# When a weight tile is loaded: one or five on the way in the sample cores of a hybrid decoder step

## The chip, the cores and the metric

One program runs on the 8 cores of a Trainium2 chip. A scalar input tells each core its role: the even cores (0, 2, 4, 6) run the prompt program, the odd cores (1, 3, 5, 7) the sample program. Cores 0 and 1, 2 and 3, and so on are neighbours. The metric is the device time of the slowest core in microseconds, as the median of several runs; the profile shows one execution, with a trace of every core. Cores 0 to 3 and 4 to 7 form the two dies.

## The reference

One inference step of a hybrid decoder trunk in float32: a state-space (Mamba-2) layer, then an attention layer over a compressed, paged cache of keys and values. It takes one prompt of 256 tokens with 16 meta tokens before it, and 8 sequences that each decode 4 new tokens with 1,024 tokens behind them. What matters here is the state-space layer of the decoding sequences:

```python
def mamba_layer(x, conv_prev, s_prev, ...):
    h = rmsnorm(x, norm_g)
    proj = h @ w_in                       # 2048 x 10304
    z, xbc, dt_raw = split(proj)
    xbc, conv_new = causal_conv(xbc, conv_prev, conv_w, conv_b)
    ... state update and output y (4096 wide) ...
    y = y * silu(z), normalized by group, * gate_norm
    return x + y @ w_out, conv_new, s     # w_out: 4096 x 2048
# later, for the attention layer:
def key_inv_rms(rows, w_uk):              # for the cached rows, page by page
    kn = einsum('...kl,lhd->...khd', rows[..., :512], w_uk)
    ss = sum(kn * kn, -1) + sum(rows[..., 512:] ** 2, -1)[..., None]
    return rsqrt(ss / 192 + eps)
```

## The kernel before

Every sample core has 2 of the 8 sequences, so 8 tokens. Its matmuls have only 8 rows of use (padded to 32), so each weight is read once from HBM, in tiles of 128 rows; most of them are 128 x 2,048 floats, 1,024 KB. The class `Stream` numbers all tiles of the program in one list: 4 of `w_uk` (0 to 3), 80 of the input projection (4 to 83; 5 rounds over 2,048 columns with 16 tiles each, called `in`), 32 of the output projection (84 to 115, `out`), 4 of `w_kv_a` (116 to 119), then the attention weights.

The tiles go through a ring of `RING = 5` buffers. SyncE issues the loads in the order of the list; ahead of the load of tile i it waits until tile i - 5 has been used (`load`, L1885 to L1896, calls `wait_used`), so up to five tiles are loaded or ready ahead of TensorE. TensorE adds to the semaphore `used` with the last matmul of each tile. `wait_used(n)` waits until the first n tiles have been used.

The sample program has three stages, one after the other. In `sample_in_stage` TensorE goes through the 80 input tiles: it waits for the tile, runs four matmuls of 32 rows (one for each quarter of 512 columns, L2132), and from the seventh tile on a part of the key norms of the cached pages: 12 matmuls of 128 x 512 (`key_norms`, by way of `mm3`, L103 to L105), 64 such parts in all. ScalarE squares their results, VectorE and ScalarE split the pages in high and low parts for them. GpSimd gathers the pages at the start. The last ten input tiles have no key norms. SyncE issues the loads of tiles 84 to 88 at the end of this stage. `sample_ssm_stage` does the convolution and the state update; its loads and stores of state (L2237 to L2246), 1,024 KB each, are issued by SyncE too. `sample_attention_part` begins with the 32 tiles of the output projection, four matmuls each (L2497), then runs the attention weights through the same ring, and gathers the cached rows by GpSimd.

A prompt core runs another program: its TensorE multiplies units of 1,024 KB weights (`p_raw`), split in high and low parts, with 272 columns of tokens, until about 780 us; a unit is loaded when the one before has been split, two buffers in turn. Then `prompt_tail` does the attention layer for a quarter of the prompt, with the weights in a ring of seven tiles (`t_slab`).

Of the kernel before, what the change touches and what calls it, by code (L numbers as in the profile page):

```python
# [19 lines left out]
KT = D_MODEL // P  # L20
# [171 lines left out]
class Entry:  # L192
# [19 lines left out]
    def load(self, sp):  # L212
        m, d = self.m, self.d

        def x(n):
            sp.dma_start(m["x"][:, 4 * n:4 * n + 4, :], d["x"][:, 4 * n:4 * n + 4, :]).then_inc(self.x_in[n], 16)

        def first(n):
            sp.dma_start(m["raw0"][:, HALVES[n]], d["a_units"][0][:, HALVES[n]]).then_inc(self.first_in[n], 16)
        x(0)  # L220
        sp.dma_start(m["norms"][:], d["norms"]).then_inc(self.gains_in, 16)
        first(0)
        x(1)
        first(1)
        x(2)
        x(3)
        sp.dma_start(m["raw1"][:], d["a_units"][1]).then_inc(self.second_in, 16)
        sp.dma_start(m["narrow"][:], d["narrow"]).then_inc(self.narrow_in, 16)
        for name in ("ones", "eps"):
            sp.dma_start(m[name][:], d[name]).then_inc(self.ones_in, 16)  # L230
        for dst, src in self.small:
            sp.dma_start(dst, src).then_inc(self.small_in, 16)
# [1624 lines left out]

S_SEQ, S_TOK, ROWS, QUARTERS = 2, 8, 32, 4
RING, SLOT = 5, 2560
S_PAGES = S_SEQ * 8  # L1860
IN_ROUNDS = 5
SPLIT = 4
# [11 lines left out]
class Stream:  # L1874
# [10 lines left out]
    def load(self, sp, i):  # L1885

        if i >= len(self.slabs):
            return
        if i >= RING:
            self.wait_used(sp, i - RING + 1)  # L1890
        src, parts = self.slabs[i]
        cols = int(np.prod(src.shape[1:]))
        dst = self.tile(i)[:, 0:cols]
        if parts:
            dst = dst.rearrange("p (a n) -> p a n", a=parts)
        sp.dma_start(dst, src).then_inc(self.landed[i % RING], 16)  # L1896
# [33 lines left out]
def sample_memory(nc):  # L1930
# [3 lines left out]
    def put(name, shape, dtype=F32, at=None):  # L1934
        m[name] = (at or s)("s_" + name, shape, dtype)
    put("ring", [P, RING, SLOT])
    put("pt", [P, S_PAGES, CHUNK])
    put("pk", [HD, S_PAGES, P])
    for name in SAMPLE_SQUARES:
# [3 lines left out]
    put("selh", [MLA_HEADS, 64])  # L1943
    put("table", [P, S_PAGES], I32)
    for name in ("idx", "idx_r"):
        put(name, [P, S_PAGES], I32)
    put("page_f", [P, S_PAGES])
    put("idx_f", [P, S_PAGES])
    put("ss_past", [P, S_PAGES, MLA_HEADS])
# [1067 lines left out]
```

## Time and profile before

| | |
|---|---|
| median of 3 runs | 1081.31 us (1074.86 to 1084.0) |
| profiled execution | 1072.97 us |
| its longest span (core 0) | 1071.3 us |
| spans of the prompt cores 0, 2, 4, 6 | 1071.3, 1042.5, 1029.1, 1038.4 us |
| spans of the sample cores 1, 3, 5, 7 | 765.6, 766.8, 779.8, 766.5 us |
| core 0: TensorE busy, DMA engines, rate | 92% of the span, 55%, 180 GB/s |
| core 1: bytes moved, rate | 204.50 MB, 267 GB/s |

The profile of the slowest core is that of a prompt core; a view of a sample core is one of core 1 or 5. In the rows, a time in front is the start in us from the beginning of the core's span, the number after it a duration in us. PE is TensorE's matmuls, PEld its weight loads, SPq an instruction that SyncE issues, DVE VectorE, ACT ScalarE, POOL GpSimd. L1896 is a line of the kernel. "x8" counts records: a float32 matmul leaves two, so x8 is one group of four matmuls. What stands in brackets is the engine's idle time before and what ended it.

### The profile page before, as it was taken

Reading aid. Unit: us, or ns where it says so; the run is one execution under the profiler, and the core shown is the slowest. Engines: PE = TensorE matmul, PEld = TensorE weight load, DVE = VectorE, ACT = ScalarE, POOL = GpSimd, SP = SyncE. Lnnn points to the kernel's source line nnn. Section 1 sums busy time; section 2 is a strip of 40 time slices with the busy share of each in tenths; the row PEclk is TensorE's granted clock in tenths of the full one; section 3 lists DMA queues with packets and bytes.
Section 4 is the critical chain, followed back from the end, with each engine's and each line's share of the span. In section 5 each row is a group of like instructions: output and inputs, shape, how many; then the busy total and the mean of one; then the engine's idle time right before and its main releaser. Section 6 shows DMA issues by size and latency. Waiting matters only on the chain. (4 is left out here: it accounts for less than half of the span.)

```text
span 1071.3 us, 17644 instructions; the slowest of 8 cores (765.6 to 1071.3 us)
## 1 busy us (share of the span) xinstructions
PE 989.9 (92%) x7238; PEld 856.8 (80%) x7238; DVE 561.3 (52%) x866; ACT 529.7 (49%) x930; POOL 584.8 (55%) x242
## 2 busy tenths in 40 slices
PE   5999999999999999999999999998889895578996
PEld 5999989999999999899989989997678561236442
DVE  6771765286358618743962676287858220025300
ACT  7466566454555746555565556457545220026410
POOL 0777766776777677667758766774457330011000
PEclk9999999999999999999999999999989897889999
DMA  7357455554557455546665664546554697525382
GB/s 280 114 179 216 166 180 173 187 178 157 194 179 178 152 184 178 148 150 182 179 163 167 169 178 143 186 158 178 178 184 154 251 330 255 176 83 178 126 301 74
DMA packets 36886, 192.52 MB, mean 180 GB/s; under 512 B 6256, under 2 KB 7472, under 8 KB 16064
## 3 DMA queue, kind: packets, MB, share of 16 engines
q1 hardware_dynamic: 36800, 191.34, 55.0%
q8 instruction: 58, 0.95, 0.4%
q14 instruction: 28, 0.23, 0.1%
HBM read 187.93 MB, written 3.39 MB: 179 GB/s over the span
## 5 line engine op out<-in xcount | busy, mean ns | idle before, releaser
L547 POOL TENSOR_TENSOR p_w_lo<-p_raw,p_w_hi 128x1024 fp32r<-128x1024 f32 x214 | 525.9, 2480 | 254.6 <-ACT p_w_hi L685 227.2
L103 PE MATMUL bank<-p_h_hi,p_w_hi 128*128 128x272 f32 x1280 | 376.1, 294 | 14.9 <-DVE p_w_lo L284 11.4
L105 PE MATMUL bank<-p_h_hi,p_w_lo 128*128 128x272 f32 x1280 | 371.0, 290 | 0.0
L104 PE MATMUL bank<-p_h_lo,p_w_hi 128*128 128x272 f32 x1280 | 368.9, 288 | 0.0
L685 ACT ACTIVATE p_w_hi<-p_raw 128x1024 fp32r<-128x1024 f32 x214 | 214.6, 1050 | 222.5 <-PE bank L105 182.2
L103 PEld LDWEIGHTS bank<-p_h_hi,p_w_hi 128*128 128x128 f32 x1280 | 241.4, 189 | 16.9 <-DVE p_w_lo L284 11.7
L104 PEld LDWEIGHTS bank<-p_h_lo,p_w_hi 128*128 128x128 f32 x1280 | 242.0, 189 | 0.3
L105 PEld LDWEIGHTS bank<-p_h_hi,p_w_lo 128*128 128x128 f32 x1280 | 241.3, 189 | 0.0
L854 DVE SCALAR_TENSOR_TENSOR p_cacc<-p_cbuf,p_conv_w,p_cacc 128x272 f32<-128x272 f32 x144 | 157.7, 1095 | 18.1 <-ACT p_cacc L694 14.7
L103 PE MATMUL bank<-p_y_hi,p_w_hi 128*128 128x272 f32 x448 | 132.9, 297 | 5.2 <-DVE p_x L847 5.2
L105 PE MATMUL bank<-p_y_hi,p_w_lo 128*128 128x272 f32 x448 | 130.2, 291 | 0.0
L104 PE MATMUL bank<-p_y_lo,p_w_hi 128*128 128x272 f32 x448 | 129.7, 290 | 0.0
L1239 POOL TENSOR_TENSOR p_w_lo<-p_raw,p_w_hi 128x1024 fp32r<-128x1024 f32 x22 | 54.0, 2477 | 126.1 <-ACT p_w_hi L1540 126.1
L103 PEld LDWEIGHTS bank<-p_y_hi,p_w_hi 128*128 128x128 f32 x448 | 85.2, 190 | 12.1 <-DVE p_x L847 5.7
L835 DVE TENSOR_TENSOR p_gate<-bank,p_rs 128x272 f32<-128x272 f32 x32 | 14.1, 441 | 151.3 <-PE bank L105 151.3
L847 DVE TENSOR_TENSOR p_x<-p_x,bank 128x272 f32<-128x272 f32 x112 | 48.7, 435 | 81.3 <-PE bank L105 81.1
L104 PEld LDWEIGHTS bank<-p_y_lo,p_w_hi 128*128 128x128 f32 x448 | 85.5, 191 | 0.0
L105 PEld LDWEIGHTS bank<-p_y_hi,p_w_lo 128*128 128x128 f32 x448 | 85.3, 190 | 0.0
L907 DVE TENSOR_TENSOR p_y<-p_y,p_gate 128x272 f32<-128x272 f32 x32 | 63.5, 2003 | 0.6
L732 ACT ACTIVATE p_dec<-p_cumb,p_cum_n 128x272 f32<-128x272 f32 x174 | 58.7, 400 | 0.1
L1354 PE MATMUL bank<-t_slab,t_hb 128*64 128x512 f32 x128 | 36.2, 708 | 22.3 <-DMA t_slab<-in_b_w_in 22.3
L1354 PEld LDWEIGHTS bank<-t_slab,t_hb 128*64 128x64 f32 x128 | 9.3, 157 | 44.4 <-DMA t_slab<-in_b_w_in 28.7
(251 smaller groups left out, 1235.9 us busy)
## 6 DMA issues: line engine op xcount, KB each, us to landing
p_raw<-in_a_units SPq DMA_DIRECT2D x111, 1024.0 KB, 5.7
t_slab<-in_b_w_in SPq DMA_DIRECT2D x20, 1024.0 KB, 14.0
t_slab<-in_b_w_out SPq DMA_DIRECT2D x16, 1024.0 KB, 9.7
p_cumb<-cum_rows SPq DMA_DIRECT2D x30, 272.0 KB, 6.8
t_slab<-in_q_units SPq DMA_DIRECT2D x6, 1024.0 KB, 39.4
p_raw<-in_kva_units SPq DMA_DIRECT2D x5, 1024.0 KB, 4.9
p_raw<-in_uk_units SPq DMA_DIRECT2D x4, 1024.0 KB, 24.5
t_w_uv<-in_w_uv SPq DMA_DIRECT2D x4, 1024.0 KB, 9.7
```

Source lines behind the costliest of these rows:

```text
L103: nc.tensor.matmul(out, a[0], b[0], start=start, stop=False)
L104: nc.tensor.matmul(out, a[0], b[1], start=False, stop=False)
L105: return nc.tensor.matmul(out, a[1], b[0], start=False, stop=stop)
L547: nc.gpsimd.tensor_tensor(w_lo[u % 2][:, c], raw[u % 2][:, c], w_hi[u % 2][:, c].bitcast(F32), ALU.subtract).then_inc(lo_done, 1)
L685: nc.scalar.activation(w_hi[u % 2][:, c], raw[u % 2][:, c], ACT.Copy).then_inc(hi_done, 1)
L732: last = nc.scalar.activation(dc[0:n, PAIR_AT[t]:PAIR_AT[t + 1]], cum_at(g, p)[0:n, e % 2, TILE_AT[t]:TOK], ACT.Relu, bias=m["cum_n"][0:n, ...
L835: nc.vector.tensor_tensor(gate[g % 2][:, k, :], src[:, 0:TOK], rs[:], ALU.mult).then_inc(in_out, 1)
L847: nc.vector.tensor_tensor(x[:, c, :], x[:, c, :], DENSE[at["o", g, c] % 2][:, 0:TOK], ALU.add).then_inc(out_out.sem, 1)
L854: ins = nc.vector.scalar_tensor_tensor(acc, buf[:, t:t + CO], m["conv_w"][:, g, k, t:t + 1], acc, op0=ALU.mult, op1=ALU.add)
L907: nc.vector.tensor_tensor(y[:, p, :], y[:, p, :], gate[g % 2][:, p, :], ALU.mult).then_inc(y_gated.sem, 1)
L1239: nc.gpsimd.tensor_tensor(w_lo[n % 2][:, c], raw[n % 2][:, c], w_hi[n % 2][:, c].bitcast(F32), ALU.subtract).then_inc(lo_done, 1)
L1354: last = nc.tensor.matmul(GATE[c][group(g), :], m["hb"][:, k, :], slab[i % RING_N][:, at:at + 512], start=k == 0, stop=k == KT - 1)
```

## The change

A list of tile numbers, `ALONE`, is added: tiles 9 to 83 and 89 to 115. The load of a tile in it waits until all tiles before it have been used (`i - 1 + 1`), where it waited for tile i - 5. The loads, their order, their buffers and all other instructions remain. Tiles 4 to 8 and 84 to 88, the first five of both projections, and everything after tile 115 keep the old wait. The prompt program does not use `Stream`.

```diff
@@ -1857,6 +1857,9 @@
 
 S_SEQ, S_TOK, ROWS, QUARTERS = 2, 8, 32, 4
 RING, SLOT = 5, 2560
+
+OUT_AT = 4 + 5 * KT
+ALONE = range(4 + RING, OUT_AT), range(OUT_AT + RING, OUT_AT + 2 * KT)
 S_PAGES = S_SEQ * 8
 IN_ROUNDS = 5
 SPLIT = 4
@@ -1887,7 +1890,7 @@
         if i >= len(self.slabs):
             return
         if i >= RING:
-            self.wait_used(sp, i - RING + 1)
+            self.wait_used(sp, i - (1 if any(i in r for r in ALONE) else RING) + 1)
         src, parts = self.slabs[i]
         cols = int(np.prod(src.shape[1:]))
         dst = self.tile(i)[:, 0:cols]
```

## Rows read from the trace of the kernel before

**Rows 1.** Span and mean granted TensorE clock of each core.

```profile
core 0: 1071.3 us, clock 0.972
core 1: 765.6 us, clock 0.839
...
core 5: 779.8 us, clock 0.830
```

**Rows 2.** Core 0, stretches: busy us (x instructions), granted clock, DMA share, GB/s.

```profile
50.00:100.00 50.00, 48.28 (x384) 47.54 (x382) 26.12 (x46) 27.22 (x37) 37.61 (x16) 1.00 0.66 202
600.00:700.00 100.00, 99.64 (x779) 94.65 (x778) 59.86 (x89) 55.51 (x96) 70.87 (x29) 1.00 0.54 164
840.00:860.00 20.00, 20.00 (x144) 14.03 (x141) 0.74 (x4) 3.53 (x7) 7.53 (x4) 0.98 0.92 341
```

**Rows 3.** SyncE of core 1, who waited for whom: us, times, longest.

```profile
SPq L1896 <- PE bank L2132: 270.1, 80, 4.4
SPq L1896 <- PE bank L2497: 99.4, 47, 5.7
```

**Rows 4.** Core 5, order of time: start us, us, engine, line, operation.

```profile
59.99 1.94 PE L2132 MATMUL bank<-s_ring,s_hT 128*32 128x512 f32 x8 [1.76 <-DMA s_ring<-in_a_w_in]
...
335.96 1.06 PE L2132 MATMUL bank<-s_ring,s_hT 128*32 128x512 f32 x8 [2.71 <-DMA s_ring<-in_a_w_in]
337.09 12.28 SPq L1896 DMA_DIRECT2D s_ring<-in_a_w_out  x5
...
347.05 1.94 PE L2132 MATMUL bank<-s_ring,s_hT 128*32 128x512 f32 x8 [0.71 <-DMA s_ring<-in_a_w_in]
...
433.51 5.96 PE L2497 MATMUL bank<-s_ring,s_yT 128*32 128x512 f32 x40 [2.85 <-PEq L2823]
...
510.66 1.50 PE L2497 MATMUL bank<-s_ring,s_yT 128*32 128x512 f32 x8 [0.60 <-DMA s_ring<-in_a_w_out]
```

**Rows 5.** Core 1, order of time: two neighbouring weight tiles.

```profile
74.13 1.07 PE L2132 MATMUL bank<-s_ring,s_hT 128*32 128x512 f32 x8
...
78.08 1.07 PE L2132 MATMUL bank<-s_ring,s_hT 128*32 128x512 f32 x8
```

**Rows 6.** Core 1, order of time: single state loads and their matmuls.

```profile
388.70 0.34 SPq L2246 DMA_DIRECT2D s_state<-in_s_state  x1
...
393.62 1.93 PE L2298 MATMUL bank<-s_state,s_cb 128*32 128x512 f32 x8 [1.54 <-DMA s_state<-in_s_state]
...
397.65 0.34 SPq L2246 DMA_DIRECT2D s_state<-in_s_state  x1
...
403.41 1.94 PE L2298 MATMUL bank<-s_state,s_cb 128*32 128x512 f32 x8 [0.86 <-DMA s_state<-in_s_state]
```

**Rows 7.** DMA issues (cores 1, 3, 0, 0): count, KB, median us to landing.

```profile
s_ring<-in_a_w_in SPq DMA_DIRECT2D x60, 1024.0 KB, 5.7
...
s_state<-in_s_state SPq DMA_DIRECT2D x1, 1024.0 KB, 7.1
...
p_raw<-in_a_units SPq DMA_DIRECT2D x9, 1024.0 KB, 4.9
...
p_raw<-in_a_units SPq DMA_DIRECT2D x11, 1024.0 KB, 6.0
```

**Rows 8.** Core 1, stretches: the same columns as the table of core 0.

```profile
440.00:490.00 50.00, 30.96 (x164) 3.63 (x160) 0.00 (x0) 0.00 (x0) 0.00 (x0) 0.74 1.01 418
545.00:575.00 30.00, 18.12 (x99) 3.84 (x100) 0.75 (x1) 2.26 (x6) 0.00 (x0) 1.00 1.01 420
550.00:560.00 10.00, 6.44 (x36) 1.27 (x31) 0.00 (x0) 0.00 (x0) 0.00 (x0) 1.00 1.01 425
```

**Rows 9.** Core 0, the stretch of the last row above.

```profile
550.00:560.00 10.00, 9.75 (x80) 9.47 (x79) 5.99 (x12) 4.73 (x9) 4.74 (x2) 1.00 0.58 207
```

**Rows 10.** Core 0, chain that ended last: start us, us, what.

```profile
881.04 32.71 DMA t_slab<-in_b_w_in
...
915.77 37.80 DMA t_slab<-in_q_units
```

## The prediction

> **What bounds the kernel now.** I read the spans first: prompt core 0 ends last, at 1071.3 us, and the slowest sample core, core 5, is done at 779.8 [rows 1]. So the changed program has 291.5 us to spare before it sets the time. Then the stretches of core 0: TensorE is busy 99.64 us of 100 at the full clock as late as 600 to 700 us [rows 2]; a prompt core's loads are hidden there, and easing the neighbour's traffic can give it nothing. The stretches between 100 and 700 look alike. Only 50 to 100 us (1.7 us idle) and the tail after 700 are open, and by the tail the sample cores have nearly finished. The whole question is therefore how much longer a sample core gets, and whether that exceeds 291.5 us.
>
> For that I read a sample core in order of time. In the input projection it uses a weight tile every 78.08 - 74.13 = 3.95 us: four matmuls of 1.07 together, then 2.88 for the key norm of one page quarter [rows 5]. A tile takes 5.7 us from issue to landing [rows 7], longer than that period, and TensorE nevertheless does not wait, because up to five tiles are on the way or ready. SyncE is what waits: 80 times for the input matmuls, 47 times for those of the out projection [rows 3]. That queue of tiles is what the change takes away.
>
> **The change, part by part.** Tiles 9 to 83 (75 loads of the input projection) and 89 to 115 (27 of the out projection) are issued only when every earlier tile has been used. No instruction is added or removed; the constants in 102 waits of SyncE change. Behind such a wait on SyncE's queue stand only the next loads, and at the end of the input stage the small loads of the state stage; behind each late load TensorE stands, in program order, with ScalarE's squares and VectorE's page splits behind TensorE.
>
> The new period is a closed loop: matmuls of the tile, issue, landing, matmuls of the next. From the last matmul to the issue it takes 337.09 - (335.96 + 1.06) = 0.07 us [rows 4]. The key norm, 2.88, runs inside the load and costs nothing; if loads were faster than 2.88 it would be the bound instead.
>
> The landing time of a load with nothing else queued on its core is the number that decides, and the kernel shows few. The state loads: 393.62 - 388.70 = 4.9 and 403.41 - 397.65 = 5.8 from issue to first matmul [rows 6], one of core 3 took 7.1 [rows 7]. Prompt cores, which load one unit at a time, show 4.9 while the sample core beside them is quiet and 6.0 while it streams [rows 7, 8]. The sample core's neighbour draws 164 to 202 GB/s up to 700 us [rows 2], between quiet and streaming, so I take 5.4 and keep 4.9 and 6.0 as ends.
>
> (The Trainium skill, "DMA: Bandwidth & Descriptors", section "Anatomy of one DMA", fits a transfer, for descriptors made by GpSimd, as about 2.0 us fixed plus bytes at 436 GB/s; an estimate from it is 4.4 us for this tile. No load of 1,024 KB in the rows above is that quick. By it the sum below would be some 102 us less, and nothing would change.)
>
> The clock. Four matmuls take 1.07 us at the full clock and 1.94 at 1.2 GHz [rows 4, 5]. In the new loop of the input projection TensorE is busy 3.95 of 6.54 us, 60%. The nearest row is 545 to 575 us of core 1, busy 18.12 of 30, also 60%, with a granted clock of 1.00 [rows 8]; against it stands 440 to 490, where four matmuls in each 2.5 us (43% at the full clock) left it at 0.74. I take the full clock where a key norm is in the loop (65 tiles) and 1.2 GHz where none is (the last 10 tiles and all 27 of the out projection, 16% busy).
>
> The sum, on core 5:
> Input projection. The fifth tile ends at 59.99 + 1.94 = 61.93 in both kernels, as all tiles up to 8 load as before. Then 65 x (1.07 + 0.07 + 5.4 = 6.54) = 425.1 and 10 x (1.94 + 0.07 + 5.4 = 7.41) = 74.1: the end comes at 561.1 instead of 347.05 + 1.94 = 348.99 [rows 4]. **+212.1 us.**
> State stage, 348.99 to 433.51: unchanged. The tiles 84 to 88 are issued next to the last input tile and stand ahead of the small loads as they do now.
> Out projection. Five tiles are in the ring and take 5.96 as now; then 27 x 7.41 = 200.1: 206.0 instead of 510.66 + 1.50 - 433.51 = 78.65 [rows 4]. **+127.4 us.**
> After it: 779.8 - 512.16 = 267.6 us of attention, with the same loads. The four tiles of the next weight are now all issued behind the last single load, and one of them, 1,152 KB, can land before the out projection ends: at 418 GB/s [rows 8] that is -2.8 us. The bandwidth works the other way. This burst moves from 512 us to 851, where the neighbour draws 341 GB/s [rows 2] instead of some 200; 420 + 341 = 761 exceeds the highest sum that I found on cores 0 and 1, 425 + 207 = 632 [rows 8, 9]. If 632 were a ceiling, the sample core would get 291 instead of 420 for the 50 us or so of the neighbour's peak and lose 50 x 129 / 291 = 22 us; if not, none. The row of 632 shows the sample core undiminished, so I stay in the lower part, +7.
> (The Trainium skill, "HBM Reference", section "Specifications (TRN2)", gives a pair of cores some 716 GB/s; an estimate from it is that 45 GB/s would be missing, 6 us. No row before shows such a pair.)
>
> 779.8 + 212.1 + 127.4 - 2.8 + 7 = 1123.5 us for core 5, above core 0's 1071.3. The profiled execution took 1.7 us more than its longest span, so the time is **1125 us**. The median of the runs before, 1081.31, lies 0.8% over that execution; it is set by prompt cores, so I don't scale the sum by it. Against 1081.31 it is 4% slower. Each 0.1 us of landing time moves it by 10.2 us.
>
> **The rivals.**
> *Short landings: the sample cores still finish first.* With 4.9 us, the lower end, the sum falls by 102 x 0.5 = 51 to 1072.5, level with core 0. At and below 4.9 the prompt cores decide again: not slower. For it speaks the 4.9 of a quiet neighbour [rows 7]; against it the 5.7 of the same loads now, and the three state loads. The prompt cores' own time then has a mechanism too: core 0's chain waits 32.7 and 37.8 us for tiles at 881 and 915 us [rows 10], where the sample core's burst would now fall. If the sample core kept 418 of 632, 214 instead of 341 GB/s would be left to it for the 49 us from 851 to 900, and 49 x (1 - 214/341) = 18 us go onto that chain. So 1073 to 1091. (The fit of the Trainium skill, "DMA: Bandwidth & Descriptors", would lead here too.)
> *The clock falls in the input loop.* At 1.2 GHz matmuls and key norm take 1.94 + 5.76 = 7.70 us, more than the landing: 65 x (7.70 - 6.54) = +75, so 1200 us. The 60% at clock 1.00 [rows 8] speaks against it, but there the idle gaps were shorter than the 2.6 us here.
> *A lighter stream frees the prompt cores.* The most that it can give before 700 us is their idle time, 1.7 + 6 x 0.36 = 3.9 us [rows 2], and after 766 the sample cores are silent before and loud afterwards. 1069 us at best, if the sample cores also stay below that; over 1% is out of reach except by chance of a run.
> *It does not do what it says.* If only one load were in flight already, nothing would change; a landing of 5.7 at a period of 3.95 [rows 5, 7] means 1.4 in flight, and up to five while TensorE is behind. I give that nothing of its own.
>
> **How the numbers follow.** Forecast 0.63; fallen clock 0.15; short landings 0.19 (0.15 of it within 1%, 0.03 slower, 0.01 faster); freed prompt cores 0.03 (0.02 faster, 0.01 the same). Three runs of the kernel spread over 0.85%, so about 1% is what can be told from no change. Slower by over 1%: 0.63 + 0.15 + 0.03 = 0.81; within 1%: 0.16; faster: 0.03. The forecast's own range takes landings of 5.1 to 6.0 us, 1094 to 1186. The range goes down to the short landings, 1073, and leaves the upper half of the fallen clock out: 1073 to 1186.
>
> **What would show it.** The slowest core should be an odd one, near 1123 us, and the page then shows a sample core. Input tiles: one every 6.5 us, landing median near 5.4, DMA rate of a sample core about 160 GB/s until 560 us, granted clock near 1.00 to 500 us. Out projection: 206 us, a tile every 7.4, clock near 0.5. Attention as long as now within some 10 us. The prompt cores: unchanged up to 700 us; their tile waits between 850 and 925 us no shorter. I am wrong if landings come out under 5 us, if the clock halves in the input loop, or if the pair of cores slow each other in the burst by more than 22 us.

## The result, and the profile after

The changed kernel takes **1161.8 us** (median of 4 runs, 1158.83 to 1166.75), beside 1078.09 for the kernel before (4 runs, 1066.52 to 1084.0): ratio **1.0856**, interval 1.0753 to 1.0958. It is 8.6% slower. Ratios, intervals and the times of the experiments below leave out runs in which one die was over 1% longer at a lower granted clock and runs over 1.5% above the fastest of their kernel on that chip, so this ratio is 1162.3 to 1070.7, the means of what is left (all four runs, and 1074.86 and 1066.52), where the two medians stand at 1.078. The forecast was 1125; the direction and the kind of core that decides are as forecast, and the profiled execution (1166.75 us, longest span 1165.0) is 41.5 us longer on core 5 than the sum said.

The spans of the kernel after, the same view as [rows 1]:

```profile
core 0: 1050.9 us, clock 0.951
core 1: 1144.6 us, clock 0.745
core 2: 1042.8 us, clock 0.973
core 3: 1152.8 us, clock 0.739
core 4: 1029.0 us, clock 0.987
core 5: 1165.0 us, clock 0.757
core 6: 1040.4 us, clock 0.977
core 7: 1144.7 us, clock 0.764
```

All four sample cores (odd) now end after all four prompt cores. The second thing to see there stands in no branch of the forecast: core 0 ends at 1050.9 and not at 1071.3.

Core 5 in order of time, the lines that answer to [rows 4]; the three added lines move L2132 to L2135 and L2497 to L2500:

```profile
83.24 6.12 PE L2135 MATMUL bank<-s_ring,s_hT 128*32 128x512 f32 x38
...
333.91 1.06 PE L2135 MATMUL bank<-s_ring,s_hT 128*32 128x512 f32 x8 [2.91 <-DMA s_ring<-in_a_w_in]
335.04 7.04 SPq L1899 DMA_DIRECT2D s_ring<-in_a_w_in  x2
340.62 1.06 PE L2135 MATMUL bank<-s_ring,s_hT 128*32 128x512 f32 x8 [2.68 <-DMA s_ring<-in_a_w_in]
...
599.39 1.94 PE L2135 MATMUL bank<-s_ring,s_hT 128*32 128x512 f32 x8 [5.08 <-DMA s_ring<-in_a_w_in]
...
687.45 6.09 PE L2500 MATMUL bank<-s_ring,s_yT 128*32 128x512 f32 x40 [2.85 <-PEq L2826]
...
888.66 1.93 PE L2500 MATMUL bank<-s_ring,s_yT 128*32 128x512 f32 x8 [6.49 <-DMA s_ring<-in_a_w_out]
896.75 1.94 PE L2500 MATMUL bank<-s_ring,s_yT 128*32 128x512 f32 x8 [6.16 <-DMA s_ring<-in_a_w_out]
```

The closed loop can be read off one turn of it: matmuls until 333.91 + 1.06 = 334.97, issue at 335.04 (0.07 later, as before), next matmuls at 340.62, so 5.58 us from issue to matmul and 6.71 for the turn, where [rows 5] had 3.95. TensorE now waits for nearly every tile. The groups of core 5, first before, then after (their columns: busy us, mean ns, then the idle time before and what ended it):

```profile
L2132 PE MATMUL bank<-s_ring,s_hT 128*32 128x512 f32 x640 | 95.6, 672 | 21.8 <-DMA s_ring<-in_a_w_in 13.1 <-issue 8.7
L2497 PE MATMUL bank<-s_ring,s_yT 128*32 128x512 f32 x256 | 51.7, 907 | 29.8 <-DMA s_ring<-in_a_w_out 27.0 <-PEq L2823 2.9
```

```profile
L2135 PE MATMUL bank<-s_ring,s_hT 128*32 128x512 f32 x640 | 105.6, 743 | 194.4 <-DMA s_ring<-in_a_w_in 194.4
L2500 PE MATMUL bank<-s_ring,s_yT 128*32 128x512 f32 x256 | 58.3, 1015 | 155.7 <-DMA s_ring<-in_a_w_out 152.9
```

Its idle time ahead of the tiles went from 21.8 to 194.4 us and from 29.8 to 155.7. On SyncE the waits are longer too (core 1, the view of [rows 3]: 270.1 became 505.0, 99.4 became 219.4; the second line also serves later weights, so its 47 and now 43 waits are not all of the out projection):

```profile
SPq L1899 <- PE bank L2135: 505.0, 76, 15.9
SPq L1899 <- PE bank L2500: 219.4, 43, 8.2
```

The stretches of core 5, columns as in [rows 8]. The granted clock is the first number behind the five engines, the last is GB/s:

```profile
250.00:350.00 100.00, 64.28 (x295) 36.91 (x296) 2.77 (x4) 18.67 (x117) 0.00 (x0) 0.93 0.45 149
450.00:560.00 110.00, 68.56 (x292) 36.67 (x292) 2.13 (x3) 15.91 (x106) 0.00 (x0) 0.80 0.46 155
760.00:860.00 100.00, 25.16 (x104) 2.63 (x104) 0.00 (x0) 0.00 (x0) 0.00 (x0) 0.50 0.41 136
900.00:1000.00 100.00, 48.50 (x253) 12.72 (x257) 5.84 (x20) 13.19 (x23) 14.91 (x16) 0.76 0.97 340
```

The input loop moves 149 to 155 GB/s at 62 to 64% busy; the out projection runs at half the clock; behind 900 us, where the old wait holds, loads move 340 GB/s.

From such lines of time each sample core's program can be cut at four points: end of the fifth input tile, end of the last one, start and end of the out projection. In us:

| | start to 5th tile | input, 75 tiles | state | out | rest | span |
|---|---|---|---|---|---|---|
| before, core 1 | 62.3 | 281.3 | 82.6 | 77.8 | 261.6 | 765.6 |
| before, core 5 | 61.9 | 287.1 | 84.5 | 78.7 | 267.6 | 779.8 |
| forecast, core 5 | 61.9 | 499.2 | 84.5 | 206.0 | 271.8 | 1123.5 |
| after, core 5 | 89.4 | 512.0 | 86.1 | 211.2 | 266.3 | 1165.0 |
| after, core 1 | 63.3 | 517.1 | 87.4 | 202.8 | 273.9 | 1144.6 |
| after, core 3 | 61.9 | 517.1 | 85.2 | 203.1 | 285.5 | 1152.8 |
| after, core 7 | 61.9 | 519.6 | 82.8 | 204.9 | 275.6 | 1144.7 |

Almost all of the difference stands in the two columns that the change touches: 517.1 - 281.3 = 235.8 and 202.8 - 77.8 = 125.0 on core 1, of 379.0 in all.

### The profile page after: what moved, and what is told of

It reads as the page before. It is cut to its first block and busy times, and to the rows that moved or that the text cites. A ratio compares the mean times of both kernels' runs of the same rounds, so it can differ in the third digit from the quotient of the medians.

```text
span 1165.0 us, 7242 instructions; the slowest of 8 cores (1029.0 to 1165.0 us)
## 1 busy us (share of the span) xinstructions
PE 598.7 (51%) x2908; PEld 271.9 (23%) x2908; DVE 95.9 (8%) x190; ACT 146.1 (13%) x637; POOL 50.5 (4%) x52
## 5 line engine op out<-in xcount | busy, mean ns | idle before, releaser
L2135 PE MATMUL bank<-s_ring,s_hT 128*32 128x512 f32 x640 | 105.6, 743 | 194.4 <-DMA s_ring<-in_a_w_in 194.4
L2500 PE MATMUL bank<-s_ring,s_yT 128*32 128x512 f32 x256 | 58.3, 1015 | 155.7 <-DMA s_ring<-in_a_w_out 152.9
L103 PE MATMUL bank<-s_uk_hi,s_a_hi 128*128 128x512 f32 x256 | 120.4, 470 | 0.0
L2156 ACT ACTIVATE s_sq<-bank 128x128 f32<-128x128 f32 x256 | 67.4, 278 | 365.7 <-PE bank L105 365.7
L104 PE MATMUL bank<-s_uk_lo,s_a_hi 128*128 128x512 f32 x256 | 111.3, 435 | 0.0
L105 PE MATMUL bank<-s_uk_hi,s_a_lo 128*128 128x512 f32 x256 | 110.1, 430 | 0.0
L103 PEld LDWEIGHTS bank<-s_uk_hi,s_a_hi 128*128 128x128 f32 x256 | 55.8, 218 | 74.8 <-issue 60.8
L2135 PEld LDWEIGHTS bank<-s_ring,s_hT 128*32 128x32 f32 x640 | 14.6, 117 | 242.4 <-DMA s_ring<-in_a_w_in 231.0
L104 PEld LDWEIGHTS bank<-s_uk_lo,s_a_hi 128*128 128x128 f32 x256 | 55.7, 218 | 10.3
L105 PEld LDWEIGHTS bank<-s_uk_hi,s_a_lo 128*128 128x128 f32 x256 | 54.8, 214 | 13.8
L2500 PEld LDWEIGHTS bank<-s_ring,s_yT 128*32 128x32 f32 x256 | 7.0, 140 | 205.7 <-DMA s_ring<-in_a_w_out 198.9
L2156 ACT ACTIVATION_READ_ACCUMULATOR s_sq<-bank 128x1 f32 x256 | 52.9, 207 | 0.0
L2500 PE MATMUL bank<-s_ring,s_ogT 128*32 128x512 f32 x128 | 24.6, 861 | 12.6 <-DMA s_ring<-in_b_w_out 11.9
L2309 PE MATMUL bank<-s_xe,s_b_of 32*128 32x512 f32 x32 | 20.8, 1046 | 7.3 <-DVE s_state L2440 7.2
```

The source lines that it names most:

```text
L103: nc.tensor.matmul(out, a[0], b[0], start=start, stop=False)
L104: nc.tensor.matmul(out, a[0], b[1], start=False, stop=False)
L105: return nc.tensor.matmul(out, a[1], b[0], start=False, stop=stop)
L2135: last = nc.tensor.matmul(ROUND[n % 2][quarter(j), :], m["hT"][:, k, :], stream.tile(i)[:, chunk(j)], start=k == 0, stop=k == KT - 1)
L2156: last = nc.scalar.activation(m["sq"][:, it % 2, h * P:(h + 1) * P], KN[it % 4][:, h * P:(h + 1) * P], ACT.Square, accum_out=m["ss_past"][ ...
L2309: nc.tensor.matmul(psum[u % 2][:, :], m["b_of"][quarter(j), b, n, :], m["xe"][quarter(j), n, :], start=True, stop=True).then_inc(signal["u ...
```

## The experiments

Two questions. The first is the sum: is the lengthening a closed loop of one load per tile, whose two halves add up, and whose length is set by the landing time? The theory says yes; the rivals are that the halves disturb each other (the clock, the neighbour) and that the landing time is the chip's own and has nothing to do with the neighbour. The second came with the result: why do the **prompt** cores end earlier, some 1030 to 1050 us, when their program is untouched? Three readings: (B1) the neighbour's loads in the tail help, or at least don't harm; (B2) it matters that the neighbouring core's program is still running, whatever it does; (B3) the end of the neighbour's program is itself a disturbance, which lasts for a while. In the expectations theory B is that sample cores still at work in the tail are what helps, and B1 to B3 are its readings; theory A is that the lighter stream ahead of the tail shortens the waits in it, theory N that the gain is chance.

The kernel before ran beside each experiment on the same chip. On the first chip (the first four experiments to be run: both halves, two in flight, 48 loads) one run of it counts, at 1049.43 us; on the second 1046.89 and 1054.3; on the third five, 1065.76 to 1081.66. The kernel before spreads that much, and much of it comes out below as waits in the tail.

### One half at a time

```diff
-ALONE = range(4 + RING, OUT_AT), range(OUT_AT + RING, OUT_AT + 2 * KT)
+ALONE = (range(4 + RING, OUT_AT),)
```

> One half of the change: only the 75 input tiles (9 to 83) load one at a time, the out projection keeps five on the way. If the two halves add up, a sample core gets the input part of the measured lengthening alone, 580.5 - 343.7 = 237 us on core 1, so about 1003 us for core 1 and 1015 to 1025 for the slowest sample core. The prompt cores then set the time. In the changed kernel they ended at 1029 to 1051 us, where the kernel before had 1029 to 1071 in its profile. Theory A (a lighter stream of the sample cores before 780 us shortens the prompt cores' waits for tiles in their tail): about 1040 us. Theory B (what helps the prompt cores is that the sample cores still run in their tail): about 1040 too. Theory N (their gain is chance of the runs): as the kernel before, 1070 to 1084.

Measured: 1037.92 us median of 4 (1033.66 to 1043.43). Spans of the sample cores 1, 3, 5, 7: 1010.8, 1007.5, 988.7, 988.3; prompt cores 1027.5 to 1031.9. Input stage 502.5 to 517.2 us, out projection 76.0 to 79.7 as before.

```diff
-ALONE = range(4 + RING, OUT_AT), range(OUT_AT + RING, OUT_AT + 2 * KT)
+ALONE = (range(OUT_AT + RING, OUT_AT + 2 * KT),)
```

> The other half: only the 27 tiles of the out projection load one at a time. Measured with both halves: 202.8 us for the out projection instead of 77.9 on core 1, +125. So core 1 near 891 us, the slowest sample core near 905. The time is that of the prompt cores. Theory A: little gain, as the input stage streams as before: 1060 to 1075. Theory B: sample cores run up to 905 us, half of the stretch 840 to 955 in which the prompt cores waited: about 1055. Theory N: 1070 to 1084.

Measured: 1041.15 us median of 5 (1038.27 to 1050.98). Sample cores 898.5, 914.5, 893.1, 897.3; prompt cores 1031.1 to 1049.3. Input stage 280.0 to 282.3, out projection 198.0 to 200.1. The time is below what either theory had put it at (A 1060 to 1075, B 1055).

What follows: each stage is lengthened by itself and leaves the other alone. By stage, on cores 1, 3, 5 and 7, the input half adds 233, 235, 215 and 220 us to the input projection, where both together add 236, 235, 225 and 237; the out half adds 120, 122, 120 and 123 us to the out projection, where both add 125, 126, 132 and 127. So the halves add up to the whole but for 8 and 3 us on cores 1 and 3 and 22 on cores 5 and 7. It also shows that either half by itself ends under the prompt cores, and both together don't. Neither half is slower than the kernel before.

### Two loads in flight

```diff
-            self.wait_used(sp, i - (1 if any(i in r for r in ALONE) else RING) + 1)
+            self.wait_used(sp, i - (2 if any(i in r for r in ALONE) else RING) + 1)
```

> Two loads on the way instead of one, in both projections. By the loop of the prediction a tile then costs half of 5.5 + 0.07 + matmuls: 3.3 us in the input projection, under the 3.95 that TensorE needs anyway, so nothing; 3.8 in the out projection instead of 2.5 to 2.9, some +27 x 1.1 = 30 us. Sample cores 795 to 815 us. The prompt cores set the time. Theory A: the input stage keeps its rate, so 1065 to 1080; theory B: sample cores end 30 us later, 1065 to 1080; theory N: 1070 to 1084. If the loop is wrong (a load does not overlap with the next one), the sample cores would be far above 815.

Measured: 1058.58, 1059.56 and 1062.42 us. Sample cores 824.7, 824.7, 820.1, 818.0. Input stage 298 to 310 us, out projection 108 to 112. The out projection is a plain check of the loop: (110.6 - 6) / 27 = 3.87 us a tile on core 1, about half of the (202.8 - 6) / 27 = 7.29 with one in flight. In the input stage the second load brings the period nearly back to the 3.95 that TensorE needs, but not all the way, which I had expected: the stage is 14 to 29 us longer than before, and the sample cores end 3 to 10 us behind the 795 to 815. Against the whole change, core 1 gets back 202.8 - 110.6 = 92 of its 125 us in the out projection, and 517.1 - 310.5 = 207 of 236 in the input stage. The prompt cores ended at 1056.6 to 1060.8, later than in both halves: the sample cores ended at 825 here, at 893 to 1011 there.

### Who sets the landing time

The sample program of the changed kernel without its neighbours: the prompt program is replaced by one small fill of VectorE, so the outputs of the prompt are not computed.

```diff
-            prompt_program(nc, psum, d, ctx, first)
...
+            t = nc.alloc_sbuf_tensor_at("idle_p", [P, 64], F32, offset=SBUF_START)
...
+            v(nc.vector.memset(t[:], 0.0))
```

> The changed kernel with the prompt program left out (an even core does one fill on VectorE; the outputs of the prompt are not computed). It gives the terms of my sum without a neighbour. If a single load lands in 4.9 us with a quiet neighbour, the out projection takes 6 + 27 x (1.94 + 0.07 + 4.9) = 193 us instead of 203 to 211, the input projection some 35 us less than with neighbours (480 instead of 512 to 519), and the attention part 262 to 268 us as in the kernel before, instead of 266 to 286: the sample cores end near 1085 us. Rival: the landing time is the sample core's own and does not hang on the neighbour, then they end at 1140 to 1165 as in the changed kernel.

Measured in one run: 1129.42 us, spans 1065.4, 1064.9, 1127.6, 1074.4. Core 1: start 53.6, input 481.9, state 85.7, out 191.1, rest 253.0. Its out projection in order of time, and its DMA issues with the median from issue to landing:

```profile
701.04 1.94 PE L2500 MATMUL bank<-s_ring,s_yT 128*32 128x512 f32 x8 [4.88 <-DMA s_ring<-in_a_w_out]
707.93 1.93 PE L2500 MATMUL bank<-s_ring,s_yT 128*32 128x512 f32 x8 [4.95 <-DMA s_ring<-in_a_w_out]
714.78 1.94 PE L2500 MATMUL bank<-s_ring,s_yT 128*32 128x512 f32 x8 [4.92 <-DMA s_ring<-in_a_w_out]
```

```profile
s_ring<-in_a_w_in SPq DMA_DIRECT2D x80, 1024.0 KB, 4.9
s_ring<-in_a_w_out SPq DMA_DIRECT2D x32, 1024.0 KB, 4.8
```

The same view of core 1 in the kernel after:

```profile
s_ring<-in_a_w_in SPq DMA_DIRECT2D x80, 1024.0 KB, 5.4
s_ring<-in_a_w_out SPq DMA_DIRECT2D x32, 1024.0 KB, 5.2
```

What follows: the neighbour adds 0.5 us to the median of a load in the input stage and 0.4 in the out projection, and 517.1 - 481.9 = 35 us (0.47 for each of 75 tiles) and 202.8 - 191.1 = 12 us (0.43 for each of 27) to the stages. So most of the landing time is there without a neighbour. With 4.9 us, the forecast's lower end, the loop keeps its form: the period of 6.85 us (714.78 - 707.93) is 1.94 + 4.91. (The Trainium skill, "DMA: Bandwidth & Descriptors", section "Anatomy of one DMA", has a fit for descriptors made by GpSimd; an estimate from it is 4.4 us for these 1,048,576 bytes. The rows of the core without a neighbour say 4.8 to 4.9 for loads that SyncE issues; they decide.)

The end time missed its expectation, near 1085, on both sides: three cores ended at 1064.9 to 1074.4, with 252.6 to 253.8 us behind the out projection, and core 5 at 1127.6, with 299.7. The first 100 us behind the out projection, core 1, then core 5:

```profile
812.00:912.00 100.00, 57.28 (x313) 15.34 (x309) 8.30 (x26) 13.19 (x23) 15.22 (x16) 0.81 0.95 384
```

```profile
828.00:928.00 100.00, 53.01 (x224) 12.42 (x224) 4.34 (x16) 8.74 (x16) 15.14 (x16) 0.68 0.88 324
```

So in this one execution a sample core's queued loads were slower, 324 GB/s for 384, beside a neighbour whose program had long ended. Whether that is what the prompt cores show, next, is open.

### Why the prompt cores end earlier

The kernel before, with 48 more loads of one tile each on the sample cores, one in flight, after their program; nothing uses what they bring:

```diff
...
+            for i in range(48):
+                sp.dma_start(m["ring"][:, 0, 0:2048], d["a_w_out"][P * (i % 32):P * (i % 32) + P, :]).then_inc(extra, 16)
+                sp.wait_ge(extra, 16 * (i + 1))
```

> The kernel before, but each sample core, when it is done, goes on with 48 loads of 1,024 KB from the out projection's weights, one at a time, without using them: 48 x 5.5 = 264 us, so it ends near 1035 to 1045 us. Everything up to 766 us is as before. Theory B (company in the tail helps the prompt cores): their spans fall to 1029 to 1051, the time to about 1045. Theory A and N: prompt cores as before, 1070 to 1084, or slower by the traffic (a prompt core's waits at 881 and 915 us longer).

Measured: 1033.27, 1037.63 and 1040.74 us. In the profiled execution the sample cores end at 1018.8 to 1033.4, the prompt cores at 1027.6 to 1036.0. Useless loads beside the tail make the kernel before quicker, with its stream ahead of the tail untouched: theory A is not needed. That alone would suit B1 and B2 alike, so the next one keeps the sample cores busy without a single load: fills of the ring by VectorE, after the sample program.

```diff
...
+            v = Serial(dve, nc.alloc_semaphore(name="sq_dve"))
+            for i in range(25):
+                v(nc.vector.memset(m["ring"][:], 0.0))
```

> The kernel before, but a sample core that is done goes on with 25 fills of the ring on VectorE (12,800 columns, about 11 us each, from the 1.34 us of a fill of 1,536 columns), without any transfer, so it ends near 1045 us. Theory B1 (the neighbour's loads in the tail are what helps the prompt cores): as the kernel before, 1066 to 1084. Theory B2 (it helps that the neighbour's program has not ended yet, whatever it does): 1035 to 1050, as with 48 loads.

Measured: 1114.61 us (4 runs, 1112.19 to 1116.07), ratio 1.0607, interval 1.0536 to 1.0678. As a program it misses: a fill took 10.7 us, as reckoned (11), but 2.9 us passed between two of them, and the sample cores ended last, at 1099.4 to 1112.6. What it tells stands in its other cores, all of them at or below 1034.4 in all four runs:

```profile
core 0: 1028.9 us, clock 0.988
core 1: 1099.4 us, clock 0.734
core 2: 1033.9 us, clock 0.985
...
core 6: 1032.3 us, clock 0.985
```

No load went beside the tail, and the prompt cores ended as early as with 48 of them. B1 falls. To tell B2 from B3, the sample program of the kernel before is replaced by one small fill, so that the neighbour has ended long ago (the outputs of the decoding sequences are not computed):

```diff
-            sample_program(nc, sample_memory(nc), psum, d, ctx)
...
+            t = nc.alloc_sbuf_tensor_at("idle_s", [P, 64], F32, offset=SBUF_START)
...
+            v(nc.vector.memset(t[:], 0.0))
```

> The sample program is left out: an odd core does one fill on VectorE and ends after some us; the outputs of the decoding sequences are not computed. The prompt program is unchanged. Theory B1 (loads of the neighbour help): the prompt cores wait in their tail as before or longer, 1066 to 1084. Theory B2 in the form that a running neighbour program helps: the same, 1066 to 1084. Theory B3 (the end of a neighbour's program disturbs the prompt cores for the next 100 to 200 us): nothing is disturbed in the tail, 1025 to 1035.

Measured: 1048.17 and 1059.0 us; ratio to the kernel before 1.0028, interval 0.976 to 1.0297. The time is below the 1066 to 1084 that B1 and B2 had been given, and above the 1025 to 1035 of B3; it agrees with the kernel before on this chip. Its spans:

```profile
core 0: 1057.2 us, clock 0.982
core 1: 10.8 us, clock 1.000
core 2: 1045.8 us, clock 0.980
...
core 6: 1038.8 us, clock 0.983
```

The end of a span does not tell of the tail alone: core 0 came to its first matmul on a tile of `t_slab` (L1312) at 864.0 us here and at 835.3 with the fills, so its late end is no wait in the tail. The time from that matmul to the end of the core, one profiled execution each, in us:

| | core 0 | core 2 | core 4 | core 6 |
|---|---|---|---|---|
| before | 235.2 | 206.0 | 192.6 | 198.9 |
| no sample program | 193.2 | 206.6 | 189.7 | 198.1 |
| 25 fills | 193.6 | 193.7 | 191.9 | 193.4 |
| after | 201.1 | 204.9 | 192.1 | 200.8 |

With no sample program cores 2 and 6 have the tail of the kernel before, 13 and 5 us longer than beside a neighbour that fills its own memory; cores 0 and 4 are not longer. The neighbours had ended a thousand microseconds earlier, so B3 falls, as far as it means a disturbance that passes. Where the tail is longer, the cores wait for its weight tiles. On core 2 without a sample program:

```profile
874.27 22.26 DMA t_slab<-in_b_w_in
...
907.09 26.87 DMA t_slab<-in_q_units
```

The units of the query weights in the last part of the run, six loads on each core, median from issue to landing; first the kernel before (core 0), then after (core 0), then the fills (core 0), then prompt cores without a neighbour's program (core 2):

```profile
t_slab<-in_q_units SPq DMA_DIRECT2D x6, 1024.0 KB, 39.4
```

```profile
t_slab<-in_q_units SPq DMA_DIRECT2D x6, 1024.0 KB, 16.4
```

```profile
t_slab<-in_q_units SPq DMA_DIRECT2D x6, 1024.0 KB, 13.4
```

```profile
t_slab<-in_q_units SPq DMA_DIRECT2D x6, 1024.0 KB, 26.3
```

Over the four prompt cores the medians are 39.4, 25.7, 12.8, 21.6 before; 12.5, 26.3, 12.9, 19.6 with no sample program; 16.4, 17.5, 14.8, 17.1 after; 13.4, 12.6, 13.6, 13.3 with the fills. Two or three of four cores stand above 19 in the first pair, none in the second. The chain of core 0 shows it as a wait. After, this answers to [rows 10], where two waits of 32.71 and 37.80 us stood:

```profile
900.35 15.21 DMA t_slab<-in_q_units
```

With the fills, the longest wait for a load on the chain of core 0 is this one, ahead of the tail:

```profile
793.63 8.75 DMA p_raw<-in_a_units
```

(The 7 to 11 us by which three tails of the kernel after exceed those with fills have their own candidate: there the neighbour loads 340 GB/s. And core 0 of that execution came to its tail 14 us late, at a granted clock of 0.81 between 60 and 200 us, where it had 1.00 before and the forecast had it unchanged; hence its 1050.9.)

Two more runs, together, put a number on it: 18 fills instead of 25, so that the sample cores end in time, and the input half once more.

```diff
-                for i in range(25):
+                for i in range(18):
```

> The kernel before with 18 instead of 25 quiet fills behind the sample program: at the measured 13.4 us a fill the sample cores end at 766 + 241 = 1007 to 1022 us, before the prompt cores. If a neighbour that is still running is what the prompt cores need in their tail (theory B2), they end at 1028 to 1034 us as with 25 fills, and the time is 1030 to 1036, 4% under the kernel before. If the 25 fills helped by reaching over the prompt cores' own end, the time goes back towards 1074.

Measured: 1030.85 to 1035.02 us in five runs, ratio 0.9582 to the kernel before, interval 0.9527 to 0.9638. In the profiled execution the sample cores end at 1006.2 to 1027.4, the prompt cores at 1025.6 to 1033.4.

```diff
-ALONE = range(4 + RING, OUT_AT), range(OUT_AT + RING, OUT_AT + 2 * KT)
+ALONE = (range(4 + RING, OUT_AT),)
```

> The input half of the change again, beside the quiet version on the same chip, for an interval: 1033 to 1043 us, ratio to the kernel before 0.955 to 0.97. Theory B2 says that its gain is the same as that of 18 fills; if easing the memory beside the prompt cores had a worth of its own, it would be under the quiet version by more than 1%.

Measured: 1037.3 to 1040.41 us in five runs, ratio 0.9635, interval 0.958 to 0.969. In the profiled execution the sample cores end at 1003.1 to 1020.1, the prompt cores at 1027.5 to 1035.7.

What follows: half of the change makes the kernel 3.6% **faster** on this chip, and 18 useless fills make it 4.2% faster, so the gain is not chance (N), and the thinner stream shows no worth of its own beside the running neighbour. In the order of when the slowest sample core ends, the slowest prompt core of a run (range over the runs, in us):

| slowest sample core | kernels | slowest prompt core |
|---|---|---|
| 11 | no sample program | 1046 to 1057 |
| 768 to 792 | before | 1045 to 1079 |
| 825 to 826 | two in flight | 1057 to 1061 |
| 898 to 915 | out half | 1037 to 1049 |
| 1008 to 1039 | input half (both times), 48 loads, 18 fills | 1029 to 1041 |
| 1110 to 1165 | 25 fills, after | 1032 to 1051 |

The tail of the prompt cores begins at about 780 us and on core 0 of the kernel before its waits for tiles end by 955 us [rows 10], and it is in the middle of them that the sample cores of the fourth row end. There the slowest prompt core, core 6, has its longest wait behind the end of its neighbour (897.3 us):

```profile
1018.13 18.36 DMA t_slab<-in_b_w_out
```

That a prompt core's tail can be longer when the sample programs have ended is shown; it is not longer every time (core 4 before, cores 0 and 4 without a sample program). **What stays open:** why a running program beside it, VectorE alone at work, keeps a core's loads short, and whether it must be the direct neighbour or any core of the chip. A version in which only one die's sample cores stay on was not tried. The size of it differs from chip to chip: the kernel before reached 1047 to 1054 on two chips and not under 1065 on the third. The intervals stand on the third.

## Why the prediction was right, and where it was wrong

The 41.5 us that the sum missed on core 5 are +27.4 at the start, +12.8 in the input projection, +1.6 in the state stage, +5.2 in the out projection and -5.5 in the rest.

**What bounds the kernel.** Right in what it said of the sample cores: 291.5 us to spare, and more than that was used up. It took the prompt cores for a fixed 1071, and that failed (last point).

**The closed loop.** Right in mechanism and nearly in size. The turn has the terms that were named (0.07 from matmul to issue; 5.58 from issue to matmul in the turn shown). Of 66 turns of core 5 up to 540 us, 51 had matmuls of about 1.07 us, and these took 6.56 us in the mean, forecast 6.54. The landing was 5.4 us in the median on core 1 (core 5's trace has none), as forecast.

**The clock, the mis-sized term of the input projection.** The forecast took the full clock for 65 tiles; the other 15 of those turns had matmuls of up to 1.94 and took 7.44 us, that is 15 x (7.44 - 6.54) = +14 of the +12.8 us by which the input stage of core 5 missed (the last tiles, at half the clock as forecast, gave a little back). The granted clock was 0.93 between 250 and 350 us and 0.80 between 450 and 560. The row at 60% busy and clock 1.00 [rows 8] had been the wrong neighbour; I had noted against it that its gaps were shorter, but no run shows that this is the reason. The rival of a fully fallen clock, 1200 us, was as far from the median as the forecast (38 us and 37), and its mechanism did not happen: TensorE ran slower in a quarter of those turns (31 of 69 on core 1), not in all. On cores 1, 3 and 7 the input stage missed by 18 to 20 us: the matmuls took 11, 13 and 7 us more than forecast, the time between a tile's matmuls and the next tile's 6, 5 and 13.

**Out projection.** 211.2 for 206.0 on core 5, 202.8 to 204.9 on the others, at half the clock, as forecast. A turn took 7.6 in the mean on core 5, 7.2 to 7.3 on the others, for 7.41.

**The start, which had no term.** On core 5 the fifth tile ended 27.4 us late. TensorE's waits on it between 20 and 100 us say where (us, times, longest):

```profile
PE bank L2126 <- issue: 45.0, 33, 3.2
```

The narrow projections ahead of the input stage lost 45.0 us to what the profile calls issue: a wait for nothing that it shows. The fifth tile ends at 83.24 + 6.12 = 89.36 for it, instead of 61.93. Cores 1, 3 and 7 started as before. It is not the change's: core 3 came as late to that point with the out half alone (79.9 us; issue 27.8) and in the kernel before with 18 fills (81.4; 21.2). Its cause stays open. Nor does it explain the median, as far as is known: in the three runs without a trace the slowest sample core took 1156.9 to 1162.2 too.

**The pair's bandwidth.** The term was +7 (with -2.8 for the early tile). Core 5's rest got no longer (266.3 for 267.6), cores 1, 3 and 7 took 12, 28 and 16 us more. That of core 3 is over the 22 us that I had named as a sign of being wrong. Without prompt cores it was 252.6 to 253.8 on these three, 21 to 32 us less, but 299.7 on core 5, so a neighbour is not the only thing that lengthens it. Between 900 and 920 us, core 1 and then core 0 of the kernel after:

```profile
900.00:920.00 20.00, 8.29 (x36) 2.44 (x39) 0.26 (x2) 1.26 (x3) 0.00 (x0) 0.52 1.00 340
```

```profile
900.00:920.00 20.00, 19.39 (x102) 8.92 (x100) 1.67 (x4) 2.31 (x5) 0.00 (x0) 1.00 0.99 343
```

So the pair moved 683 GB/s, above the 632 that I had taken for a possible ceiling, and the sample core was cut from 420 to 340, while core 0 kept the 341 of [rows 2]. (The Trainium skill, "HBM Reference", section "Specifications (TRN2)", gives each of two streaming cores about 358 GB/s of some 716; both cores here come close to it, and an estimate from the pair figure, 6 us missing in the 50 us of the peak, is less than three of the four sample cores lost.) The term was too small on three cores by 8 to 24 us.

**The step that failed: "A lighter stream frees the prompt cores", at most 3.9 us.** I had bounded a gain on the prompt cores by their idle time before 700 us and had said that behind 766 the sample cores could only be louder, so that the tail's waits would be "no shorter", with 18 us more under the short landings. The opposite happened: the two waits on core 0's chain, 70 us together, became one of 15.21, its tail took 201.1 us instead of 235.2, and it ended at 1050.9 in the profiled execution; in the other three runs the slowest prompt core was at 1034.3 to 1038.2. The bound reasoned only with bandwidth that the neighbour takes, though the two waits of [rows 10] fell where the sample cores had already ended (765.6 to 779.8) and took none; the runs showed the longest tails beside sample cores whose program has ended, and 18 fills there took 4.2% off the time. Why, is open. For the forecast time this made no difference, as the sample cores ended 100 us later. Had the change been its input half, the same working would have said "within 1%" where the chip on which it was best measured gave 3.6% faster.

**The other rivals.** Short landings: 4.9 us did occur in the input projection, without a neighbour, and then three sample cores took 1065 to 1074 us, near the 1072.5 of this rival; beside one the medians were 5.3 to 5.4 there. "It does not do what it says" fell with the first turn of the loop.

## What to carry to other kernels

Where a stream of loads is issued one by one, each turn costs work plus landing; so write that loop down before a queue is made shallower, and read its landing time from single loads beside the same neighbour. A second load in flight gives back most of it, 88% of the loss in the input stage here and 74% in the out projection. And look at what the whole chip does at the time of a stall: a core's waits for tiles may depend on whether its neighbour is still at work, so a shorter program on one core is not free for the others, and a test with no loads in it (the fills) is the quickest way to tell bandwidth from the rest.

## What the runs showed of the hardware that was not expected

- A prompt core's queued loads in the tail take 12.6 to 13.6 us (median of six, over four cores) beside a neighbour that only fills memory by VectorE, and 12.5 to 39.4 us beside one whose program has ended, five of eight cores above 19. Time of the kernel: 0.9582 with 18 fills. The cause is open.
- A load of 1,024 KB issued by itself takes 4.8 to 4.9 us from issue to landing in the median with no neighbour at work, and 4.9 to 5.4 beside one.
- A TensorE that is busy 62 to 64% of a stretch with a gap of some 2.5 us in every 6.6 was granted 0.80 to 0.93 of its clock, with slower matmuls in 15 of 66 turns; busy 25.16 of 100 us at half speed, it stayed at 0.50.
- Two cores of a pair moved 340 + 343 GB/s at the same time; alone, the same sample core moved 424 in its densest 20 us (860 to 880 us, without prompt cores).
